# First tile's attention slots, row buffers of the third tile's norm, and the start's casts, copies and masks in a two-layer hybrid decoder on 8 cores

## The chip, the cores and the metric

The kernel runs on all 8 cores of one Trainium2 chip (trn2). Each core works alone on 4 of the 32 sequences; there is no traffic between cores. The metric is the device time in microseconds of the slowest core, the median over runs. Engines: TensorE (PE) multiplies matrices, VectorE (DVE), ScalarE (ACT) and GpSimd (POOL) do elementwise work, and SyncE (SP) issues DMAs.

## The reference

The reference is a decoder trunk of two layers on x (32, 2048, 1024) in float32. Layer 0 normalizes x, projects it, and splits the result into q, k, v and a GLU input; layer 1's mixer is a causal pooling and a gated product over chunks. Cut to what matters here:

```python
hn = rms_norm(h, mix_norm[i])
if i % 2 == 0:
    z = hn @ a_w_in[j] + a_b_in[j]                        # (B,S,1792)
    attn = sliding_window_attention(q, k, v, a_sinks[j])  # window 128, blocks of 128, sinks
    conv = conformer_conv(c, ...)   # GLU, causal depthwise conv 31, LayerNorm, silu
    h = h + jnp.concatenate([attn, conv], axis=-1) @ a_w_out[j]
else:
    z = hn @ c_w_in[j]                                    # (B,S,1536)
    pool = multiscale_pool(...); sgu = chunked_spatial_gating(...)
    h = h + jnp.concatenate([pool, sgu], axis=-1) @ c_w_out[j]
h = h + swiglu(rms_norm(h, ffn_norm[i]), ffn_w_gate[i], ffn_w_up[i], ffn_w_down[i])
...
return rms_norm(h, final_norm)
```

## The kernel before

**Tiles and phases.** A core's 4 sequences are cut into 16 tiles of 512 tokens, each four row blocks b of 128. A mixer "A" is layer 0's (attention and convolution), "C" layer 1's. `mix` lists the mixers: m = 0 is A of tile 0, m = 1 A of tile 1, m = 2 C of tile 0, m = 3 A of tile 2 (the third tile), m = 4 C of tile 1 and so on. The feed-forward of position p runs beside mixer m = p + 1. Position p = -1 has no feed-forward: it is the start, where the first tile's mixer (m = 0) runs alone.

**Slots.** Every position is 68 slots s long. Each engine's program is written by walking the same slots, and in each slot the feed-forward's work comes first and then the mixer's. The tables at the head of the file (lines 48 to 67) say in which slot a step of a mixer stands. Engines don't run in lockstep: a slot number fixes only the order of the instructions on each engine, and semaphores do the rest. TensorE has in slots 0 to 43 one feed-forward group of 8 matmuls each (gate, up), in 44 to 67 the down projection; a weight slab of 1 MB lasts four slots. Slabs of the feed-forward lie in `ringF` (5 buffers), those of the mixers in `ringM` (3 buffers).

**Attention.** A tile has 8 units p (row block b, head group). Unit p's steps are: scores on TensorE in slot `A_S[p]` (7, 11, 15, ...); in the same slot VectorE adds the mask and takes the maximum (`softmax_max`); ScalarE takes the exponentials in `A_EXP`; `A_PN`: VectorE (`softmax_norm`) and then ScalarE normalize half each; `A_PT`: TensorE turns the probabilities (`turn_p`, L696) and ScalarE copies them from PSUM; `A_V`: TensorE multiplies with the values (L712) and ScalarE evicts. From the third tile on (`pe_turns` false for m > 3) a DMA does the turn instead. The convolution has four groups in `A_CV` (22, 26, 30, 34), each 36 matmuls (L730) and one eviction on VectorE; statistics in `A_CST`, normalization in `A_CLN`; in `A_CT` TensorE turns the result for m <= 3 (L744), and ScalarE applies the silu.

**The convolution's input G.** The GLU's result is shuffled across partitions by 16 small DMAs (`shuffles`, L506). In the first tile SyncE issues them, in slot 14 (`A_SH`), after all that stands before in its queue.

**The start.** The weights lie in HBM in float32. GpSimd issues DMAs that cast them to bfloat16 on the way (`cast`, L1342): "M" 1, 0, 2 at the very start, then 3 (into `actb`), 4, 5. SyncE copies each cast slab to the scratch `wscr` in HBM (`keep_M`, `keep_F`), from which later tiles load it. GpSimd also builds the convolution's 18 weight blocks (`conv_block`, L1314) after the slots of `CVB_AT`, and SyncE copies them (`CVB_KEEP`, L1534). VectorE casts the masks (`masks`, L1060).

**The norms.** The input of a mixer is normalized by ScalarE row block by row block (`mix_row`) into a bfloat16 row buffer (`nrow`), turned (by TensorE for m <= 2, from m = 3 on by a DMA transpose that SyncE issues, `turn_m`, L1472) into `hnT_M`, and multiplied with the gain on VectorE. For m = 3, 5, ... this happens in slots 32, 33, 36, 37 (`C_ROW`) of the C mixer before. There `nrow` gives buffers 2 and 3 of `row4` by turns, so `row_free` makes blocks 2 and 3 wait for the transposes of 0 and 1. The output side of a mixer normalizes into `row4[b]` for the feed-forward (`out_row`, slots 45, 47, 49, 51 of a C mixer).

**The end.** `ffn_tail` takes the variances of the last feed-forward, GpSimd the power -1/2, and `finish` applies the final norm; SyncE stores.

## Time and profile before

| | us |
|---|---|
| median of the runs | 5316.23 |
| lowest of the runs | 5312.49 |
| profiled execution, its time | 5306.75 |
| its span (first to last instruction, slowest core) | 5305.2 |
| spans of the eight cores | 5291.2 to 5305.2 |

All views are of the profiled execution on its slowest core, core 7. Times are counted from the start of its span, so that a timeline row can be placed: the first tile's stage lasts to about 172 us, position p = 0 to about 340, p = 1 to about 540. Each later position lasts some 160 us. A row of a timeline gives the start, the length, the engine, the line of the kernel, the operation with output and input, how many were merged, and in brackets how long the engine had been idle before and what ended that.

### The profile page before, as it was taken

The numbers are of one execution on the slowest core, as the hardware profiler recorded it, in microseconds if no ns is written. First come the engines' busy times: TensorE is split into PE (matmuls) and PEld (weight loads), VectorE is DVE, ScalarE is ACT, GpSimd is POOL, SyncE is SP. The second block draws the span as 40 slices with busy tenths as digits, with TensorE's granted clock in tenths as the row PEclk, the third lists the DMA queues.
The fourth block names the chain that finished last, engine by engine and source line by source line (L and its number), as shares of the span: only waits on it lengthen the run. The fifth ranks groups of instructions, "written<-read, shape, count | busy, mean of one in ns | idle before, by whom it ended". The sixth has DMA issues, their size and how long they took to land.

```text
span 5305.2 us, 80528 instructions; the slowest of 8 cores (5291.2 to 5305.2 us)
## 1 busy us (share of the span) xinstructions
PE 5155.3 (97%) x27280; PEld 2433.9 (46%) x27280; DVE 2609.3 (49%) x4452; ACT 2012.2 (38%) x4248; POOL 508.1 (10%) x815
## 2 busy tenths in 40 slices
PE   4897999999999999999999999999999999999999
PEld 2443444444444444444444444444444444444444
DVE  4543544645545455544545545455544555445443
ACT  3532433434334343433434334343333433434321
POOL 3111100101010010100101010000100101010000
PEclk7998999999999999999999999999999999999999
DMA  9899985866658566675766657566675666657544
GB/s 212 190 241 189 230 227 165 217 186 191 209 168 235 165 198 194 193 221 161 215 189 198 206 164 227 160 199 205 186 219 167 209 196 193 207 170 217 168 134 139
DMA packets 546370, 1028.70 MB, mean 194 GB/s; under 512 B 399665, under 2 KB 400049, under 8 KB 455858
## 3 DMA queue, kind: packets, MB, share of 16 engines
q1 hardware_dynamic: 515298, 970.06, 60.6%
q0 software_dynamic: 30672, 53.50, 6.7%
q8 instruction: 228, 3.74, 0.3%
q14 instruction: 172, 1.41, 0.1%
HBM read 888.17 MB, written 83.89 MB: 183 GB/s over the span
## 4 chain that ended last, share of the span: by engine, by line
PE 92%; DMA 4%; DVE 2%; issue 1%; ACT 1%; POOL 1%; SPq 0%; DVEq 0%; ACTq 0%; POOLq 0%
PE psum L536 44%; PE psum L551 22%; PE psum L560 8%; PE psum L601 8%; PE psum L764 4%; PE psum L730 2%; DMA ringF<-wsrc 1%; PE psum L684 1%; DMA hnTM<-arena 1%; PE psum L712 1%; ACT catB L837 1%; PE psum L634 1%; DMA arena<-hnTM 0%; POOL ringF L1314 0%; DMA wscr<-ringM 0%
## 5 line engine op out<-in xcount | busy, mean ns | idle before, releaser
L536 PE MATMUL psum<-hnTF,ringF 128*128 128x512 bf16 x11264 | 2575.3, 380 | 28.5 <-DVE th L1045 28.5
L536 PEld LDWEIGHTS psum<-hnTF,ringF 128*128 128x128 bf16 x11264 | 1082.3, 98 | 1303.0 <-issue 64.4
L551 PE MATMUL psum<-ringF,actb 128*128 128x512 bf16 x5632 | 1254.9, 379 | 1.8 <-DMA ringF<-wsrc 1.8
L551 PEld LDWEIGHTS psum<-ringF,actb 128*128 128x128 bf16 x5632 | 549.3, 98 | 662.7 <-issue 4.9
L837 ACT ACTIVATE th<-psum 128x512 f32<-128x512 f32 x704 | 419.0, 595 | 931.2 <-PE psum L536 929.6
L1045 DVE SCALAR_TENSOR_TENSOR th<-th,psum 128x512 f32<-128x512 f32 x704 | 481.4, 684 | 456.4 <-ACT th L837 455.8
L1037 DVE TENSOR_TENSOR actb<-psum,th 128x512 bf16<-128x512 f32 x704 | 487.0, 692 | 413.1 <-PE psum L536 356.9
L560 PE MATMUL psum<-hnTM,ringM 128*128 128x512 bf16 x2144 | 507.2, 380 | 2.9 <-DVE hnTM L1037 2.9
L1037 DVE TENSOR_TENSOR h<-psum,h 128x512 f32<-128x512 f32 x256 | 176.9, 691 | 648.6 <-PE psum L601 648.6
L837 ACT ACTIVATE arena<-h 128x512 bf16<-128x512 f32 (+1 forms) x316 | 224.5, 710 | 498.4 <-DVE h L1037 485.6
L1306 POOL TENSOR_TENSOR stat<-stat,col_mh 128x1 f32<-128x1 f32 x320 | 198.5, 631 | 2145.6 <-DVE stat L1045 2008.2
L837 ACT ACTIVATE sqj<-h 128x512 bf16<-128x512 f32 x256 | 161.4, 631 | 540.5 <-DVE h L1045 537.0
L1045 DVE SCALAR_TENSOR_TENSOR h<-psum,h 128x512 f32<-128x512 f32 x256 | 176.7, 691 | 384.9 <-PE psum L551 384.9
L560 PEld LDWEIGHTS psum<-hnTM,ringM 128*128 128x128 bf16 x2144 | 210.0, 98 | 256.9 <-issue 5.9
L837 ACT ACTIVATE arena<-h,stat 128x1024 bf16<-128x1024 f32 x252 | 283.9, 1146 | 59.0 <-DMA hnTM<-arena 34.4
L601 PE MATMUL psum<-ringM,catA 128*128 128x512 bf16 x1024 | 264.5, 381 | 6.4 <-ACT catB L837 6.4
L601 PE MATMUL psum<-ringM,catB 128*128 128x512 bf16 x1024 | 263.5, 380 | 0.0
L764 PE MATMUL psum<-ringM,hnTM 128*128 128x512 bf16 x1024 | 241.9, 379 | 0.0
L837 ACT ACTIVATE arena<-arena,small 128x256 f32<-128x256 f32 (+1 forms) x384 | 185.8, 500 | 115.6 <-DVE small L1037 65.0
L506 POOL DMA_DIRECT2D G<-arena x240 | 130.6, 552 | 667.3 <-DVE arena L1045 661.8
L1037 DVE TENSOR_TENSOR hnTF<-hnTF,cols_s 128x1024 bf16<-128x1024 bf16 x112 | 136.9, 1222 | 74.4 <-DMA hnTF<-arena 74.4
L837 ACT ACTIVATE arena<-psum 128x512 f32<-128x512 f32 (+2 forms) x140 | 88.8, 634 | 217.1 <-PE psum L764 213.3
(123 smaller groups left out, 3354.9 us busy)
## 6 DMA issues: line engine op xcount, KB each, us to landing
ringF<-wscr SPq DMA_DIRECT2D x455, 1024.0 KB, 6.2
ringM<-wscr SPq DMA_DIRECT2D x210, 1024.0 KB, 6.6
ringF<-wscr SPq DMA_DIRECT2D x60, 768.0 KB, 5.2
h<-x SPq DMA_DIRECT2D x64, 512.0 KB, 10.5
out<-h SPq DMA_DIRECT2D x64, 512.0 KB, 7.9
wscr<-ringF SPq DMA_DIRECT2D x29, 1024.0 KB, 14.0
ringF<-wsrc POOLq DMA_DIRECT2D x25, 1024.0 KB, 18.8
ringM<-wscr SPq DMA_DIRECT2D x30, 512.0 KB, 6.0
```

The lines of the kernel that those rows point to most:

```text
L506: e.dma_start(out=G[q * 32:q * 32 + 32, i * 4:i * 4 + 4, 8:136], in_=gluS[i * 32:i * 32 + 32, :, q, :]).then_inc(d_sh if t else d_sh0, 16)
L536: i = e.matmul(bank4(s % 4), lhsT=wt[:, k, c0:c0 + 128], rhs=hnT_F[:, :, k, :], start=k == 0, stop=k == KD - 1)
L551: i = e.matmul(bank(b), lhsT=actb[:, f, b * 128:(b + 1) * 128], rhs=wt[:, f - lo, :], start=f == 0, stop=f == NF - 1)
L560: i = e.matmul(bank4(bk), lhsT=wt[:, k, c0:c0 + 128], rhs=hnT_M[:, :, k, :], start=k == 0, stop=k == KD - 1)
L601: j = e.matmul(bank(4 + i % 4), lhsT=lhs(k, b), rhs=wt[:, k, :], start=k == 0, stop=k == KD - 1)
L634: i = e.matmul(psum[:, 5, b * 128:(b + 1) * 128], lhsT=hnT_M[:, b, k, :], rhs=wt[:, k, 128:256], start=k == 0, stop=k == KD - 1)
L730: j = e.matmul(psum[:, B_CV, cc * 128:(cc + 1) * 128], lhsT=G[:, i * 4 + cc, mo:mo + 128], rhs=wt[:, k * 128:k * 128 + 128], start=mo == 0 ...
L764: i = e.matmul(bank(4 + b), lhsT=hnT_M[:, b, k, :], rhs=w5(nC(j))[:, k, :], start=k == 0, stop=k == KD - 1)
L837: act = lambda o, i, f, **kw: e.activation(out=o, in_=i, func=f, **kw)
L1037: return e.tensor_tensor(out=o, in0=a, in1=b, op=op)
L1045: return e.scalar_tensor_tensor(out=o, in0=a, scalar=s, in1=b, op0=op0, op1=op1)
L1306: e.tensor_tensor(out=v, in0=v, in1=col_mh[:], op=ALU.pow).then_inc(sem_, 1)
```

## The change

- **Slots by kind of tile.** `kind` is 0 for the first tile, 1 for the second and third (m = 1, 3), 2 for the rest. `A_PN`, `A_PT`, `A_V` and `A_CT` get a table for each. For kind 0: normalization two slots later (s + 5), turn at s + 6, values at s + 7, the convolution's turn at 44. For kind 1: turn at s + 7, values at s + 9, the convolution's turn at 44. Kind 2 is as before.
- **Row buffers.** For m = 3, 5, ... blocks 0 and 1 lie in `row4[2]` and `row4[3]`, blocks 2 and 3 in two buffers in `pp1`. The wait in `row_free` goes; in `out_row` blocks 2 and 3 of a C mixer wait for transposes 0 and 1 instead of 2 and 3.
- **Masks.** ScalarE casts them after the first tile's norm, with a semaphore of its own.
- **Casts.** After cast 1 GpSimd waits for all four blocks of the first tile's x before it issues casts 0 and 2.
- **Blocks and copies.** Convolution blocks 12 to 15 stand in slot 5 (before: 7), 16 and 17 in slot 7 (before: 11). SyncE copies slab 2 in slot 4 (before: 9) and the last two groups of blocks in slots 15 and 16, behind the shuffles; the second tile's x is loaded in slot 15 (before: 3).
- **End.** In the last position `finish` of block b - 1 follows the variance of block b.

```diff
-A_PN = tuple(s + 3 for s in A_S)
-A_V = tuple(s + 8 for s in A_S)
-A_PT = (14,) + tuple(s + 1 for s in A_V[:7])
+A_PN = (tuple(s + 5 for s in A_S), tuple(s + 3 for s in A_S), tuple(s + 3 for s in A_S))
+A_PT = (tuple(s + 6 for s in A_S), tuple(s + 7 for s in A_S), ())
+A_V = (tuple(s + 7 for s in A_S), tuple(s + 9 for s in A_S), tuple(s + 8 for s in A_S))
...
-A_CT = 42
+A_CT = (44, 44, 42)
...
-CVB_AT = {0: (0, 1, 2, 3), 2: (4, 5, 6, 7), 4: (8, 9, 10, 11), 7: (12, 13, 14, 15), 11: (16, 17)}
-CVB_KEEP = (3, 5, 8, 11, 13)
+CVB_AT = {0: (0, 1, 2, 3), 2: (4, 5, 6, 7), 4: (8, 9, 10, 11), 5: (12, 13, 14, 15), 7: (16, 17)}
+CVB_KEEP = (3, 5, 8, 15, 16)
...
+    kind = lambda m: 0 if m == 0 else 1 if pe_turns(m) else 2
...
+        rowP = [view(pp1, i * 2 * KB, 1024, BF) for i in range(2)]
...
-        nrow = lambda m, b: (rowA1[b] if m == 1 else row4[2 + b % 2] if mix[m][0] == "A" and m > 1 else row4[b])
+        nrow = lambda m, b: (rowA1[b] if m == 1 else (row4[2 + b] if b < 2 else rowP[b - 2]) if mix[m][0] == "A" and m > 1 else
+                             row4[b])
...
-                if s in A_V:
-                    values(m, t, A_V.index(s))
-                if pe_turns(m) and s in A_PT:
-                    turn_p(t, A_PT.index(s))
-                if pe_turns(m) and s in (A_CT, A_CT + 1):
-                    turn_conv(t, s - A_CT)
+                if s in A_V[kind(m)]:
+                    values(m, t, A_V[kind(m)].index(s))
+                if s in A_PT[kind(m)]:
+                    turn_p(t, A_PT[kind(m)].index(s))
+                if pe_turns(m) and 0 <= s - A_CT[kind(m)] < 2:
+                    turn_conv(t, s - A_CT[kind(m)])
...
                 if kd == "A":
                     w.wait_ge(a_sq, 4 * t + 4)
-                    if m > 1 and b >= 2:
-                        w.wait_ge(d_tM[b - 2], 16 * n_tM(m))
...
                 if kd == "C" and t + 2 < nt and b >= 2:
-                    w.wait_ge(d_tM[b], 16 * n_tM(m + 1))
+                    w.wait_ge(d_tM[b - 2], 16 * n_tM(m + 1))
...
+                    w.wait_ge(d_cst, 16)
+                    act(mask2[:], cst0[:, K_MASK:K_MASK + 512].rearrange("p (a s) -> p a s", s=256), AF.Copy).then_inc(
+                        k_mask, 1)
                     w.wait_ge(k_vec, 2)
...
+                    if p == NP_ - 1 and b > 0:
+                        finish(p, b - 1)
...
             cast("M", 1)
+            for b in range(NB):
+                w.wait_ge(d_x0[b], 16)
             cast("M", 0)
             cast("M", 2)
...
-                        if s == 3 and nt > 1:
+                        if s == 15 and nt > 1:
                             load_x(1)
-                        if s == 9:
+                        if s == 4:
                             keep_M(2)
```

The same tables are used in ScalarE's, VectorE's and SyncE's walk over the slots.

ScalarE in the first tile, from the exponentials of an odd unit (`catB,small`; even units use `arena`) to those of the next; `small` holds a unit's maxima, sums and reciprocals. Before:

```order
L837 ACTIVATE catB,small<-catB,small 128x256 x4
L837 ACTIVATE small<-small 128x4
L837 ACTIVATE pp<-catB,small 128x256 x2
L837 ACTIVATE catA<-psum 128x256
L837 ACTIVATE pp<-psum 128x1024
L837 ACTIVATE arena,small<-arena,small 128x256 x4
```

and now:

```order
L842 ACTIVATE catB,small<-catB,small 128x256 x4
L842 ACTIVATE small<-small 128x4
L842 ACTIVATE arena<-psum 128x1024
L842 ACTIVATE catA<-psum 128x256
L842 ACTIVATE pp<-catB,small 128x256 x2
L842 ACTIVATE arena,small<-arena,small 128x256 x4
```

Before, the exponentials of a unit are followed by its own normalization (`pp<-catB,small`). Now the turned copy (`arena<-psum 128x1024`) and the eviction of the values product (`catA`) of the unit before stand between them.

TensorE in the first tile around the second convolution group (`ringF,G`); before:

```order
L696 MATMUL psum<-identb,arena 128x128 x8
L730 MATMUL psum<-ringF,G 128x128 x36
L684 MATMUL psum<-kT,catA 128x256 x4
L712 MATMUL psum<-arena,vtok 64x256 x4
L696 MATMUL psum<-identb,pp 128x128 x8
```

and now:

```order
L701 MATMUL psum<-identb,arena 128x128 x8
L735 MATMUL psum<-ringF,G 128x128 x36
L717 MATMUL psum<-arena,vtok 64x256 x4
L689 MATMUL psum<-kT,catA 128x256 x4
L701 MATMUL psum<-identb,pp 128x128 x8
```

The values product (`vtok`) has moved ahead of the next scores (`kT`).

ScalarE in position p = 1 from the third tile's row 2 (h2) to the first tile's `out_row` (h0), `th` being the feed-forward's tanh; before, where one more `h0` row that waits for `d_tM3` follows:

```order
L837 ACTIVATE arena<-h2,stat 128x1024 [waits a_pow,d_tM0]
L837 ACTIVATE arena<-h2,stat 128x1024 [waits a_pow,d_tM1]
L837 ACTIVATE th1<-psum 128x512 [waits f_ev,f_mm]
L837 ACTIVATE th0<-psum 128x512 [waits f_ev,f_mm]
L837 ACTIVATE th1<-psum 128x512 [waits f_ev,f_mm]
L837 ACTIVATE arena,stat<-h0 128x512 [waits m_res,o_sq,c_cat]
L837 ACTIVATE arena,stat<-h0 128x512 [waits m_res,o_sq] x3
L837 ACTIVATE arena<-h0,stat 128x1024 [waits o_pow]
L837 ACTIVATE arena,stat<-h0 128x512 [waits m_res,o_sq] x2
L837 ACTIVATE arena<-h0,stat 128x1024 [waits o_pow]
L837 ACTIVATE arena,stat<-h0 128x512 [waits m_res,o_sq] x2
L837 ACTIVATE arena<-h0,stat 128x1024 [waits o_pow,d_tM2]
```

and now:

```order
L842 ACTIVATE pp1<-h2,stat 128x1024 [waits a_pow] x2
L842 ACTIVATE th1<-psum 128x512 [waits f_ev,f_mm]
L842 ACTIVATE th0<-psum 128x512 [waits f_ev,f_mm]
L842 ACTIVATE th1<-psum 128x512 [waits f_ev,f_mm]
L842 ACTIVATE arena,stat<-h0 128x512 [waits m_res,o_sq,c_cat]
L842 ACTIVATE arena,stat<-h0 128x512 [waits m_res,o_sq] x3
L842 ACTIVATE arena<-h0,stat 128x1024 [waits o_pow]
L842 ACTIVATE arena,stat<-h0 128x512 [waits m_res,o_sq] x2
L842 ACTIVATE arena<-h0,stat 128x1024 [waits o_pow]
L842 ACTIVATE arena,stat<-h0 128x512 [waits m_res,o_sq] x2
L842 ACTIVATE arena<-h0,stat 128x1024 [waits o_pow,d_tM0]
L842 ACTIVATE arena<-h0,stat 128x1024 [waits o_pow,d_tM1]
```

The waits for transposes (`d_tM`) have left the rows of the third tile, which now lie in `pp1`; what waits for transposes 0 and 1 is the last two `h0` rows, with three tanh and the statistics rows in front.

## Rows read from the trace of the kernel before

**Rows 1.** The page: busy time, and the DMA row of the forty slices

```profile
PE 5155.3 (97%) x27280; PEld 2433.9 (46%) x27280; DVE 2609.3 (49%) x4452; ACT 2012.2 (38%) x4248; POOL 508.1 (10%) x815
...
DMA  9899985866658566675766657566675666657544
```

**Rows 2.** TensorE's waits from 0 to 172 us: total, times, longest

```profile
PE psum L730 <- DMA G<-arena: 17.5, 1, 17.5
```

**Rows 3.** TensorE's waits from 172 us to the end: total, times, longest

```profile
PE psum L536 <- DVE th L1045: 28.5, 1, 28.5
...
PE psum L712 <- ACT arena L837: 4.0, 2, 2.0
PE psum L744 <- DVE hnTM L1042: 3.8, 2, 1.9
```

**Rows 4.** The timeline of all engines from 425 to 505 us

```profile
441.08 12.25 PE L536 MATMUL psum<-hnTF,ringF 128*128 128x512 bf16 x56
...
465.06 1.85 SPq L1426 DMA_DIRECT2D ringF<-wscr  x1
471.89 1.15 ACT L837 ACTIVATE arena<-h,stat 128x1024 bf16<-128x1024 f32 x1 [26.50 <-DMA hnTM<-arena]
473.12 14.23 SPq L1472 DMA_TRANSPOSE hnTM<-arena  x2
480.99 1.15 ACT L837 ACTIVATE arena<-h,stat 128x1024 bf16<-128x1024 f32 x1 [7.94 <-DMA hnTM<-arena]
...
483.56 3.57 PE L536 MATMUL psum<-hnTF,ringF 128*128 128x512 bf16 x8 [28.50 <-DVE th L1045]
```

**Rows 5.** The DMA transposes of line 1472 from 430 to 500 us

```profile
L1472 SPq DMA_TRANSPOSE hnTM<-arena x4: 5140/8079/18068, 438.9 to 482.2; - x4
...
DMA to landing us min/median/max: 7.1/24.1/34.6
```

**Rows 6.** The feed-forward's slab loads (line 1426), 430 to 520 us

```profile
DMA to landing us min/median/max: 5.8/9.8/22.5
```

**Rows 7.** The timeline of the first tile, one attention unit

```profile
104.11 1.22 DVE L1037 TENSOR_TENSOR arena<-psum,mask 128x1024 f32<-128x1024 f32 x1
...
107.28 0.51 ACT L837 ACTIVATE arena<-arena,small 128x256 f32<-128x256 f32 x1 [0.86 <-DVE small L1037]
...
109.56 0.16 DVE L1037 TENSOR_TENSOR small<-small 128x4 f32<-128x4 f32 x1 [2.38 <-ACT small L837]
...
110.89 0.91 ACT L837 ACTIVATE arena<-arena,small 128x256 bf16<-128x256 f32 x2 [1.43 <-DVE arena L1041]
111.31 1.22 DVE L1037 TENSOR_TENSOR catB<-psum,mask 128x1024 f32<-128x1024 f32 x1
...
113.33 1.02 ACT L837 ACTIVATE arena<-psum 128x1024 bf16<-128x1024 bf16 x1 [1.25 <-PE psum L696]
```

**Rows 8.** The timeline of the first tile, TensorE and SyncE

```profile
50.93 5.30 PE L560 MATMUL psum<-hnTM,actb 128*128 128x512 bf16 x16 [3.88 <-DMA actb<-wsrc]
...
87.05 10.63 SPq L506 DMA_DIRECT2D G<-arena  x16
...
99.67 3.73 PE L730 MATMUL psum<-ringF,G 128*128 128x128 bf16 x36 [17.49 <-DMA G<-arena]
...
144.26 1.87 PE L601 MATMUL psum<-ringM,catA 128*128 128x512 bf16 x4 [1.69 <-ACT catB L837]
```

**Rows 9.** DMA issues by line, 0 to 175 us: size, median us to landing

```profile
actb<-wsrc POOLq DMA_DIRECT2D x1, 1024.0 KB, 29.7
wscr<-actb SPq DMA_DIRECT2D x1, 1024.0 KB, 10.2
```

**Rows 10.** The timeline of the first tile, GpSimd's blocks and VectorE

```profile
24.71 23.52 POOL L1314 TENSOR_TENSOR ringF<-actb 128x1024 bf16<-128x1024 f32 x12 [2.96 <-DMA actb<-cvs]
...
49.02 7.52 DVE L1045 SCALAR_TENSOR_TENSOR small<-small,nsink 128x4 f32<-128x4 f32 x1
```

**Rows 11.** The timeline of the end

```profile
5294.22 4.87 DVE L1045 SCALAR_TENSOR_TENSOR h<-h,stat,gfin 128x1024 f32<-128x1024 f32 x4
```

More of the change, by code:

```diff
@@ L351, in build @@
         d_sh0 = sem("d_sh0")
+        k_mask = sem("k_mask")
         d_out = [sem("d_out%d" % i) for i in range(NB)]
@@ L949, in mix_a @@
                     j.then_inc(a_pa, 1)
-                if s in A_V:
-                    p = A_V.index(s)
+                if s in A_V[kind(m)]:
+                    p = A_V[kind(m)].index(s)
                     b, gp = divmod(p, 2)
@@ L955, in mix_a @@
                         AF.Copy).then_inc(ea_o, 1)
-                if pe_turns(m) and s in A_PT:
-                    p = A_PT.index(s)
+                if s in A_PT[kind(m)]:
+                    p = A_PT[kind(m)].index(s)
                     w.wait_ge(a_t, 8 * t + p + 1)
@@ L963, in mix_a @@
                 if pe_turns(m):
-                    if s in (A_CT, A_CT + 1):
+                    hf = s - A_CT[kind(m)]
+                    if 0 <= hf < 2:
                         w.wait_ge(a_pa, 8 * t + 8)
-                        w.wait_ge(a_lt, 2 * t + s - A_CT + 1)
+                        w.wait_ge(a_lt, 2 * t + hf + 1)
                         v = bankb(B_CV).rearrange("p (c q n) -> p c q n", q=NPH, n=128)
                         for c in range(2):
-                            silu(t, 2 * (s - A_CT) + c, v[:, c, :, :])
+                            silu(t, 2 * hf + c, v[:, c, :, :])
                 elif s in A_CAT:
@@ L1058, in constants @@
                 i.then_inc(k_vec, 1)
-            def masks():
-                w.wait_ge(d_cst, 16)
-                e.tensor_copy(out=mask2[:], in_=cst0[:, K_MASK:K_MASK + 512].rearrange("p (a s) -> p a s", s=256)).then_inc(
-                    k_vec, 1)
             def ffn_slot(p, s):
@@ L1297, in vector @@
                     ffn_tail(p)
-            for b in range(NB):
-                finish(NP_ - 1, b)
+            finish(NP_ - 1, NB - 1)
         def gpsimd(e):
@@ L1482, in mix_a @@
                 if not pe_turns(m):
-                    if s in A_PN:
-                        p = A_PN.index(s)
+                    if s in A_PN[2]:
+                        p = A_PN[2].index(s)
                         w.wait_ge(a_pa, 8 * t + p + 1)
```

13 lines of the change are left out of this document (6 added, 7 removed).

## Prediction

> **What bounds the kernel now.** I read the share of busy time first: TensorE is busy 97% of the span [rows 1], so only the 150 us in which it stands still can be won, and no engine is worth relieving for its own sake. The DMA row of the same page shows that the 16 DMA engines are full (eights and nines) in the first seven of forty slices and at five to seven tenths from there on. Then TensorE's waits, split at 172 us, where the first tile's own stage ends and the feed-forward begins. Before it, beside the first norm and many short waits in the attention chain, there is one of 17.5 us for the shuffled convolution input G [rows 2]. After it one wait stands out: 28.5 us at one place, put down to VectorE [rows 3]. The others there that the change touches are four of some 2 us each: two for turned probabilities, two for the normalized convolution. The timeline around the long wait names the real cause [rows 4]: ScalarE stood still for 26.50 us and then again until 480.99 before it could write normalized rows 2 and 3 of the third tile, because they go into the buffers of rows 0 and 1, whose DMA transposes had not been read out. Its feed-forward tanh stood behind that; VectorE and TensorE behind the tanh. The four transposes took up to 34.6 us from issue to landing [rows 5].
>
> So two places matter: the first tile (0 to 172 us) and the third tile's norm (438 to 490 us).
>
> **The third tile's norm.** Rows 2 and 3 now go to `pp1`, and ScalarE no longer waits there. TensorE, which finished the first output-projection group at about 455.1, goes straight on: 28.5 us gone. The matmul group after the wait also took 3.57 instead of 1.9 us, since the granted clock had fallen to its low level (1.2 GHz) in the wait; with the next group I count 2.5 us for this.
>
> What is late next? (a) The wait has moved, not gone: rows 2 and 3 of the second norm (the feed-forward's, slots 49 and 51) must now wait for transposes 0 and 1. A group of eight matmuls takes 1.73 us (56 in 12.25, less the overlap) [rows 4]. From slot 42 to slot 52 stand ten feed-forward groups, seven output-projection groups and three turns of 0.45: 30.8 us, so slot 52 comes at 485.9. Transposes 0 and 1 had landed at 471.9 and 481.0 by then: no wait, with 1 to 4 us to spare. (b) The weight slab of slots 52 to 55 is issued at 465.06 by SyncE, behind transposes 0 and 1, as before. The slowest slab load of this stretch landed after 22.5 us [rows 6]; if that was this one, 487.6, a wait of 1.7, taken as 2. (c) Slab 31, for slot 56 (487.9 + 4 x 1.3 + 0.4 = 493.5), is behind transposes 2 and 3 in SyncE's queue. These took 14.23 us to issue; issued back to back after 466.9 they end at 481 at the earliest, and at 487.4 as before if it is the draining of the DMA rings that holds the issue. With 9.8 us to land that is 490.8 to 497.2, a wait of 0 to 3.7; I take 2. Sum: 28.5 + 2.5 - 2 - 2 = **-27**. Bounds: -31 (no new wait) and -9 (rival 1).
>
> **The slots of tiles 2 and 3.** With the values product one slot later than before, TensorE has a feed-forward group (1.73 us) more in front of it; the two waits of 2.0 us for the turned probabilities [rows 3] go, but for 0.3, and with each a group at the low clock (1.7). The convolution's turn moves from slots 42 and 43 to 44 and 45: its waits of 1.9 go too [rows 3]; the wait of its second half for the silu behind the table load grows by 0.4. That is 1.7 + 1.7 + 1.5 = 4.9 us a tile. In tile 3 it counts in full: -5. In tile 2 I count nothing: it comes before the landings of (b) and (c), which are bound to the DMA queues, full from 190 to 490 us, so that TensorE would only wait longer there. Bounds 0 and -10.
>
> **The first tile.** x no longer shares the DMA engines with casts 0 and 2, but these start about 14 us later. Their slabs are then no earlier than before; I put slab 3 (the second half of the GLU weights, for which TensorE waited until 50.93 [rows 8]) at 48.5, as load_x(1), 2 MB, is out of its way. Bounds 45 and 54. The mask cast costs ScalarE half of the 1.15 us that twice its size takes [rows 4], ahead of its first eviction, while TensorE is still at the first projection; nothing else is queued behind it there, and without that cover it would be 0.6 us.
>
> The G chain is cured: in SyncE's queue the shuffles, issued from 87.05 on, stood behind five copies of the convolution's blocks, the copy of slab 3 to HBM and the second tile's x; now x and two of the block copies come behind them. The copy of slab 3, issued at 48.6 and landing in 10.2 us as before [rows 9], is done by then, and the GLU itself at 63.8 (below: its last pair of groups, eviction and product); so the shuffles go out from 64 on, take 10.63 us to issue and 2 to land, and G is there at 77, not at 99.67 [rows 8].
>
> But the new slots stretch the attention chain. Before, one of the eight units (block, head group) takes 7.20 us (VectorE's mask additions at 104.11 and 111.31 [rows 7]): maximum 3.17 on VectorE, exponentials 2.28 on ScalarE, normalization 1.33 and the convolution's eviction; ScalarE's share of the normalization, the turn and the values product lie beside the next unit. In the new order VectorE takes the maximum of unit p+1 before the normalization of unit p, ScalarE puts the exponentials of p+1 before the turned probabilities of p, and TensorE puts the values product of p before the scores of p+2. Each engine is in order, so this is one ring: maximum 3.17, normalization 1.33, ScalarE's half 0.91, exponentials 2.28, turned copy 1.02, values product and scores at the low clock 1.2 = 9.9 us per unit [rows 7]. From the fourth unit on a convolution group stands between turn and values product: 3.73 us at the low clock [rows 8], 1.4 more than what it lies beside, nothing at the high one. I take 11.0.
>
> From slab 3 at 48.5: two GLU groups 5.3, unit 0's exponentials free at 54, second pair of groups, unit 1's mask addition at 56.5; then 10.75 (the GLU's tail), 10.0, 11.4 and three times 11.0 bring unit 7's to 121.7. The first convolution stands at 83.7, so G hardly makes it wait. From there to the output projection: maximum, normalization of 6, exponentials of 7, statistics, normalization of 7, turn, values, table load, both silus: 22.3. The sum is 144.0, against 144.26 before [rows 8]: **0**. The 17.5 us for G are spent on a slower ring. Bounds: -8 (clock high, slab at 45) and +7.5 (slab at 54, clock low throughout).
>
> On GpSimd the convolution's blocks run 16 in a row now, not 12 and 4. The row shows what this does to VectorE: a 128x4 operation that takes 0.16 us lasted 7.52, until four blocks of 1.9 were over [rows 10]. I let it end with the run, at 51.4 (20 + 16 x 1.96), before the exponentials of unit 0. The Trainium skill (SBUF — State Buffer, Who interferes with whom) has it that a VectorE instruction with two SBUF inputs and a GpSimd one that reads SBUF exclude each other for the whole instruction, whoever comes first. By that rule VectorE would lose one block, 1.9 us, wherever the run ends; by the row it loses what is left of the run. Here, 51.0 against 51.4: the same sum; it would be 4.6 us apart if the run started as late as before, at 24.71.
>
> **The tail.** Final norms are mixed with the variances: two operations of 0.16 come between the four of 1.22 [rows 11]. +0.4.
>
> **Sum.** -27 - 5 + 0 + 0.4 = -31.6, on the profiled execution's span of 5305.2 and time of 5306.75. Another core, whose long wait was shorter, then ends last; I give 0.6 for that: -31. The median of the runs is 9.5 above the profiled time, so I subtract from the median: 5316.2 - 31 = **5285**.
>
> **Rivals.**
> 1. The DMA queues take the gain back (13%). For it: they are full, and one transpose took 18.07 us to issue. If transposes 2 and 3 each take that: 466.9 + 36.1 + 9.8 = 512.8, 19.3 us behind slot 56 instead of 2: -31 + 17.3, 5302. Against: those two took 14.23 together, as the casts drained.
> 2. The first tile keeps its 7.2 us ring (8%): if what I call one ring overlaps, the first convolution at 83.7 instead of 99.67 moves all by 16: 5269. Against it is the order of the instructions.
> 3. The first tile gets slower (12%): slab 3 at 54, low clock, and the copy of slab 3 as slow as the slab's own transfer, 29.7 us [rows 9]: 48.6 + 29.7 + 13 = 91.3 for G, 7.6 after TensorE comes to it at 83.7. Together +15, 5300. Against: the copy took 10.2.
> 4. Slower than before (5%): transposes 2 and 3 issue in 18.07 each, and slab 31 then takes as long as the slowest transfer here, 34.6: 466.9 + 36.1 + 34.6 = 537.6, a wait of 44 at slot 56: -31 + 42, 5327. It decides from a landing after 526.5 on.
>
> That the third tile's rows don't free ScalarE can hardly be: no wait stands in front of them in the new order.
>
> **How the numbers follow.** The forecast (62%) is 5285, with 5276 to 5293 from its own bounds. To reach eight in ten I go to half of rival 2 and include rivals 1 and 3: 5268 to 5303. Two per cent is 106 us, about what a measurement of this kernel can tell from no change; no case comes near it, since TensorE's idle time is 150 us in all and the start can't be empty of it. Within 2%: 98%; 1% on either side.
>
> **What would show it.** Right: no wait over 5 us on TensorE between 440 and 500 us; short waits for weight slabs near 487 and 493 instead; mask additions of the first tile 10 to 11.4 us apart, TensorE at G without a wait, output projection at 144 +- 8; in tiles 2 and 3 no 2 us wait at the first values product. Wrong: a wait of 10 us or more at slots 49 to 56 (rivals 1, 4), or mask additions 7 us apart (rival 2).

## The result and the profile after

The changed kernel's median is 5307.56 us; that of the kernel before, in runs taken beside it, 5318.18. The ratio is 0.9983, with a 95% interval from 0.9975 to 0.9991: 9 us faster (5 to 13), where 31 were forecast. 5307.56 also lies above the stated range of 5268 to 5303. The profiled execution has a slowest span of 5304.6 us, on core 5 (the other cores 5285.7 to 5303.3), against 5305.2 on core 7 before.

The page of the profile after, busy time and the DMA row of the forty slices, for [rows 1]:

```profile
PE 5158.5 (97%) x27280; PEld 2433.6 (46%) x27280; DVE 2605.4 (49%) x4451; ACT 2012.0 (38%) x4249; POOL 505.7 (10%) x815
...
DMA  9799985756657566675756657566665767657533
```

The long wait of [rows 3] is gone. TensorE's waits of the changed kernel, from 172 us to the end (line, what it waited for: total, times, longest):

```profile
PE psum L556 <- DMA ringF<-wscr: 12.8, 2, 11.6
PE psum L735 <- DMA G<-arena: 8.2, 4, 5.1
...
PE psum L556 <- DMA ringF<-wsrc: 5.5, 2, 3.9
PE psum L541 <- DMA ringF<-wscr: 4.0, 1, 4.0
PE psum L717 <- ACT arena L842: 2.2, 4, 0.9
```

In its place stand waits for weight slabs, 12.8 us at line 556 and 4.0 at line 541: 16.8 us on this core in the place of 28.5. The two of 2.0 for the turned probabilities have become four of 0.6 on the mean.

TensorE's waits of the changed kernel from 0 to 172 us:

```profile
PE psum L701 <- ACT pp L842: 20.8, 4, 5.7
PE psum L701 <- ACT arena L842: 20.6, 4, 5.7
PE psum L565 <- DMA actb<-wsrc: 8.3, 1, 8.3
```

The wait for G of [rows 2] (17.5) has gone, and TensorE waits 41.4 us at the turn of the probabilities (line 701), where it had waited 19.0 before (line 696 there).

To see where the time went, I read the same four points on all eight cores of each kernel: the first matmul of the first tile's output projection, the first feed-forward matmul of position 1, that of its slot 42 (around the third tile's norm), and the first of position 2. The table has their means over the eight cores of one profiled execution, with the mean span; the ratio is that of the timed runs. In r3's executions one half of the cores ran at a lower granted clock (0.96 against 0.99 in the profiled one), so its row reads cores 4 to 7 alone and gives no ratio.

| kernel | output projection | position 1 | its slot 42 | position 2 | span | ratio to before, 95% |
|---|---|---|---|---|---|---|
| before | 143.2 | 354.0 | 479.4 | 536.9 | 5299.0 | |
| changed | 150.7 | 361.9 | 462.1 | 533.9 | 5297.3 | 0.9983 [0.9975, 0.9991] |
| r1_rows_only | 144.2 | 354.3 | 454.8 | 515.3 | 5280.3 | 0.9949 [0.9918, 0.9981] |
| r2_no_x_wait | 147.2 | 356.8 | 457.1 | 526.6 | 5289.5 | 0.9953 [0.9917, 0.9989] |
| r3_old_slots (cores 4 to 7) | 128.2 | 339.1 | 439.3 | 505.1 | 5264.9 | |
| r4_late_turns | 148.6 | 361.1 | 461.2 | 535.5 | 5297.3 | 0.9959 [0.9916, 1.0002] |
| r5_kind1_old | 148.8 | 359.6 | 460.2 | 527.2 | 5290.6 | 0.9978 [0.9965, 0.9990] |
| r6_old_slots_no_wait | 127.4 | 340.7 | 440.9 | 511.8 | 5273.3 | 0.9933 [0.9914, 0.9953] |
| r7_slots0_only | 158.1 | 369.0 | 496.6 | 553.9 | 5318.8 | 1.0019 [0.9998, 1.0040] |
| r8_fewer_casts | 148.1 | 361.3 | 461.5 | 516.8 | 5280.8 | 0.9963 [0.9950, 0.9977] |
| r9_combined | 128.1 | 341.1 | 441.4 | 496.7 | 5265.3 | 0.9919 [0.9890, 0.9947] |
| r10_combined_split | 131.1 | 343.6 | 443.7 | 499.0 | 5265.8 | 0.9926 [0.9894, 0.9957] |
| r11_before_fewer_casts | 145.5 | 357.7 | 477.4 | 534.9 | 5300.5 | 0.9979 [0.9960, 0.9998] |
| r12_r6_kind1_old | 127.7 | 341.0 | 441.2 | 514.4 | 5279.5 | 0.9945 [0.9928, 0.9962] |

Three steps can be read off the first two lines: the changed kernel loses 7.5 us in the first tile, is 17.3 ahead at slot 42 of position 1, where the stall was, and has only 3.0 of them left 70 us later. One profiled execution of a kernel can differ from another by some microseconds, and this holds for the points too, though each is a mean of eight cores. Four kernels have the changed first tile and the wait for x (changed, r4, r5, r8): their output projections stand at 150.7, 148.6, 148.8 and 148.1. Three have the first tile of before (before, r1, r11): 143.2, 144.2 and 145.5. So the loss in the first tile is some 5 us on these means, and 7.5 is the largest reading that they allow. Differences of 2 or 3 us between two rows are not for arguing. The ratios of r1, r2 and r4 come from one chip on which the kernel before varied more than elsewhere, hence their wide intervals.

### The profile page after: what moved, and what is told of

It is laid out like the page before. It is cut to its first block, busy times and chain, and to the rows that moved or that the text cites. A ratio compares the mean times of both kernels' runs of the same rounds, so it can differ in the third digit from the quotient of the medians.

```text
span 5304.6 us, 80504 instructions; the slowest of 8 cores (5285.7 to 5304.6 us)
## 1 busy us (share of the span) xinstructions
PE 5158.5 (97%) x27280; PEld 2433.6 (46%) x27280; DVE 2605.4 (49%) x4451; ACT 2012.0 (38%) x4249; POOL 505.7 (10%) x815
## 4 chain that ended last, share of the span: by engine, by line
PE 89%; DMA 4%; DVE 2%; ACT 1%; issue 1%; SPq 1%; POOL 0%; DVEq 0%; ACTq 0%; POOLq 0%
PE psum L541 43%; PE psum L556 20%; PE psum L565 9%; PE psum L606 8%; PE psum L769 4%; PE psum L735 3%; DMA ringF<-wsrc 1%; DMA arena<-hnTM 1%; ACT catB L842 1%; SPq L1476 1%; DMA ringF<-wscr 1%; DMA actb<-wsrc 1%; PE psum L689 1%; PE psum L717 1%; PE psum L639 1%
## 5 line engine op out<-in xcount | busy, mean ns | idle before, releaser
L556 PE MATMUL psum<-ringF,actb 128*128 128x512 bf16 x5632 | 1259.9, 380 | 18.3 <-DMA ringF<-wscr 12.8
L842 ACT ACTIVATE arena<-h 128x512 bf16<-128x512 f32 (+1 forms) x288 | 195.1, 677 | 485.6 <-DVE h L1044 476.0
L842 ACT ACTIVATE arena<-h,stat 128x1024 bf16<-128x1024 f32 x224 | 253.2, 1146 | 24.9 <-POOL stat L1308 24.0
```

The source lines that it names most:

```text
L556: i = e.matmul(bank(b), lhsT=actb[:, f, b * 128:(b + 1) * 128], rhs=wt[:, f - lo, :], start=f == 0, stop=f == NF - 1)
L842: act = lambda o, i, f, **kw: e.activation(out=o, in_=i, func=f, **kw)
```

## The experiments

**r1_rows_only.** The kernel before with only the row buffers: `nrow`, `row_free` and `out_row` as in the change.

```diff
-                    if m > 1 and b >= 2:
-                        w.wait_ge(d_tM[b - 2], 16 * n_tM(m))
...
-                    w.wait_ge(d_tM[b], 16 * n_tM(m + 1))
+                    w.wait_ge(d_tM[b - 2], 16 * n_tM(m + 1))
```

> The kernel before with the four row buffers alone. Theory Q (in position 1 the DMA queues are the bound; the stall at the third norm was where they caught up): the stall of 21 to 28 us goes, but TensorE waits 10 to 15 us for the weight slabs of slots 52 to 67 and 3 to 5 us for one of position 2; net 8 to 14 us faster than before, 5302 to 5308. Theory P (the prediction's): slab waits of 4 us together, 25 to 29 us faster, near 5289.

Position 2 starts 21.6 us earlier than before, and the mean span is 18.7 shorter. From 440 to 560 us TensorE waits once, here on core 7:

```profile
PE psum L538 <- DMA ringF<-wscr: 6.4, 1, 6.4
```

Theory Q, which I had formed from the profile after, said 8 to 14 us faster, and theory P 25 to 29. The profiles lie between them, the ratio's interval (10 to 44 us faster) takes in both; but there is no wait of 10 to 15 us in position 1. On the eight cores TensorE's waits for these slabs, from slot 52 on and at the first slab of position 2, add up to 0 to 10.3 us, 4.5 on the mean: that is what the forecast had (4), and theory Q's 13 to 20 did not come. So the row buffers do alone most of what was forecast of them, and more than the whole change gives (mean span over the timed executions 5282.5, against 5294.9 for the changed kernel).

**r2_no_x_wait.** The changed kernel without GpSimd's wait for x.

```diff
-            for b in range(NB):
-                w.wait_ge(d_x0[b], 16)
             cast("M", 0)
```

> The changed kernel without GpSimd's wait for x before casts 0 and 2. Theory Q: TensorE reaches the second half of the GLU weights 4 to 6 us earlier (near 51 instead of 56), the output projection of the first tile at 145 to 147 instead of 148 to 154; of these 5 us at most half is left at the end, as the queues of positions 0 and 1 bound what follows: 0 to 3 us faster than the changed kernel. Rival: the wait is not what made that slab late; it stays at 55 to 57 and the time is the same.

TensorE comes to the second half of the GLU weights at 52.6 to 54.4 us on the eight cores (55.4 to 59.4 in the changed kernel, 49.7 to 51.4 before). The output projection is 3.5 us earlier, as expected; but position 2 starts 7.3 earlier: the gain grew instead of shrinking. The size of the wait's cost is not settled by this pair. The five kernels with the wait (changed, r3, r4, r5, r8) come to that slab at 57.2, 55.4, 55.4, 55.8 and 55.6 on the mean of their cores, the four without it and with the same order of blocks (r2, r6, r9, r12) at 53.4, 54.3, 54.9 and 55.1: 1.5 us apart on the mean, not 3.8.

**r3_old_slots.** The changed kernel with the first tile's attention slots of before.

```diff
-A_PN = (tuple(s + 5 for s in A_S), tuple(s + 3 for s in A_S), tuple(s + 3 for s in A_S))
-A_PT = (tuple(s + 6 for s in A_S), tuple(s + 7 for s in A_S), ())
-A_V = (tuple(s + 7 for s in A_S), tuple(s + 9 for s in A_S), tuple(s + 8 for s in A_S))
+A_PN = (tuple(s + 3 for s in A_S), tuple(s + 3 for s in A_S), tuple(s + 3 for s in A_S))
+A_PT = ((14,) + tuple(s + 9 for s in A_S[:7]), tuple(s + 7 for s in A_S), ())
+A_V = (tuple(s + 8 for s in A_S), tuple(s + 9 for s in A_S), tuple(s + 8 for s in A_S))
...
-A_CT = (44, 44, 42)
+A_CT = (42, 44, 42)
```

> The changed kernel with the first tile's attention slots of before (kind 0 alone). If the one-unit ring is what the new slots cost: mask additions 7 to 8.5 us apart where a convolution group doesn't stand between, output projection at 133 to 140 instead of 150. If the wait for G comes back or the unit is bound by something else: 147 or later. At the end theory Q leaves less than half of a gain of 12 us (5 at most faster than the changed kernel), theory P all of it.

The output projection comes 22.5 us earlier than in the changed kernel, and the span of cores 4 to 7 is 32 shorter. That execution was the shortest of its kind: over seven executions read in the same way the mean span is 5270.5, against 5294.9 over the changed kernel's 14, so 24 shorter. Nothing was taken back either way. Theory Q's "less than half" fell here.

**r4_late_turns.** The changed kernel with SyncE issuing the third tile's transposes 2 and 3 later.

```diff
-                    if s in C_ROW:
-                        turn_m(m + 1, C_ROW.index(s))
+                    turns = C_ROW if t else C_ROW[:2] + (45, 46)
+                    if s in turns:
+                        turn_m(m + 1, turns.index(s))
```

> The changed kernel with SyncE issuing transposes 2 and 3 of the third tile in slots 45 and 46, behind the slab loads of slots 40 and 44 instead of ahead of them. If it is the order in SyncE's queue: the wait of 7 to 12 us at slot 56 shrinks to 0 to 3 and 5 to 10 us are left at the end. If it is the volume on the DMA engines (theory Q): the waits move to later slabs or to the gain of the turned blocks, and the time stays within 3 us of the changed kernel.

The timeline of its core 5, SyncE and TensorE:

```profile
470.97 5.46 SPq L1430 DMA_DIRECT2D ringF<-wscr  x3
476.53 29.18 SPq L1476 DMA_TRANSPOSE hnTM<-pp  x2
```

```profile
527.58 7.13 PE L556 MATMUL psum<-ringF,actb 128*128 128x512 bf16 x24 [13.29 <-DMA ringF<-wscr]
...
541.63 3.48 PE L541 MATMUL psum<-hnTF,ringF 128*128 128x512 bf16 x8 [6.92 <-DMA ringF<-wscr]
```

The loads did go first, and the slab of slot 56 was in time. The transposes then took 29.18 us to issue, and the next slab behind them was 13.29 late. The wait had moved; position 2 starts 1.6 later. It isn't the order in the queue.

**r5_kind1_old.** The changed kernel with the slots of the second and third tile as before (turn at s + 9, values at s + 8, the convolution's turn at 42).

```diff
-A_PT = (tuple(s + 6 for s in A_S), tuple(s + 7 for s in A_S), ())
-A_V = (tuple(s + 7 for s in A_S), tuple(s + 9 for s in A_S), tuple(s + 8 for s in A_S))
+A_PT = (tuple(s + 6 for s in A_S), (14,) + tuple(s + 9 for s in A_S[:7]), ())
+A_V = (tuple(s + 7 for s in A_S), tuple(s + 8 for s in A_S), tuple(s + 8 for s in A_S))
...
-A_CT = (44, 44, 42)
+A_CT = (44, 42, 42)
```

> The changed kernel with the attention slots of the second and third tile as before (kind 1 alone). Theory V (from 180 to 520 us the DMA engines are full, and position 2 starts when some 112 MB have been moved, whatever TensorE does before): the short waits of 2 us at the first values product and the convolution's turn come back, TensorE is 3 us later inside position 0, but position 2 starts at the same 532 to 536, and the end is 0 to 5 us later than the changed kernel (third tile alone). Rival: the new slots themselves delay what the DMA queues carry; position 2 then starts 5 us or more earlier than in the changed kernel.

Position 2 starts 6.7 us earlier than in the changed kernel, which is the rival's sign; but its first tile, the same program, was 1.9 faster by chance, the ratios are the same within their intervals, and r12 below tests it again and finds the opposite sign. In the third tile the new slots are worth 2.8 us (the stretch from group 12 of position 2 to position 3 takes 137.0 before, 136.7 here, 134.2 in the changed kernel).

**r6_old_slots_no_wait.** r3 and r2 together.

> The changed kernel with the first tile's attention slots of before and without GpSimd's wait for x. Output projection at 124 to 128 (old slots alone gave 128, the wait 3.5), position 2 from 495 to 505, cores of an undisturbed die 5253 to 5263, 40 us or more faster than before. If the DMA volume took a gain at the start back, it would stay above 5285.

The output projection is at 127.4, as expected. The timeline of its core 5, VectorE's mask additions and TensorE:

```profile
86.74 1.23 DVE L1044 TENSOR_TENSOR arena<-psum,mask 128x1024 f32<-128x1024 f32 x1
...
93.94 1.21 DVE L1044 TENSOR_TENSOR catB<-psum,mask 128x1024 f32<-128x1024 f32 x1
```

```profile
495.17 21.79 PE L556 MATMUL psum<-ringF,actb 128*128 128x512 bf16 x88 [14.05 <-DMA ringF<-wscr]
```

The additions are 7.20 us apart, as in [rows 7]. But position 2 starts at 511.8, not at 495 to 505: of the 16.8 us that the first tile is ahead of r1, 3.5 are left there, behind slab waits of up to 16 us. This one is the absorption that theory Q spoke of. The span missed too: 5273.3, where 5253 to 5263 was expected.

**r7_slots0_only.** The kernel before with the first tile's new slots (A_PN at s + 5, A_PT at s + 6, A_V at s + 7, A_CT at 44), the masks on ScalarE and the changed end; nothing else.

> The kernel before with the first tile's new slots (with the mask cast on ScalarE and the changed end, which should weigh nothing), while G, the copies and the x load stay as they were. If the ring is the cost: mask additions 9.5 to 11 us apart after G, output projection 10 to 20 us later than before, 153 to 165; the stall at the third norm absorbs part, 5320 to 5335. If the new slots cost only together with the early G: output projection within 3 us of before, 5316.

VectorE's mask additions and TensorE in its first tile, on core 1:

```profile
104.73 1.23 DVE L1046 TENSOR_TENSOR arena<-psum,mask 128x1024 f32<-128x1024 f32 x1
...
115.29 1.23 DVE L1046 TENSOR_TENSOR catB<-psum,mask 128x1024 f32<-128x1024 f32 x1
```

```profile
158.35 1.87 PE L606 MATMUL psum<-ringM,catA 128*128 128x512 bf16 x4 [1.69 <-ACT catB L842]
```

10.56 us a unit with the old G as well: the ring is a matter of the slots alone. The output projection is 14.9 later, and the end too (span +19.8; the ratio leaves 1 us faster to 21 slower).

**r8_fewer_casts.** The changed kernel with two of the five casts ahead left to position 2.

```diff
-    ahead = (0, 3, 7, 8, 12) if nt > 1 else tuple(range(17))
+    ahead = (0, 3, 12) if nt > 1 else tuple(range(17))
```

> The changed kernel with two of the five weight slabs that are cast ahead in position 1 cast in position 2 instead, where they are used: the same work in all, 2 MB less ahead of position 2. Theory V: the slab waits at slots 52 to 67 of position 1 shrink from 10 to 13 us to 0 to 6 and position 2 starts 6 to 10 us earlier; what position 2 then waits for its own casts may take some of it back. Rival (latency of the queue, not volume): position 2 starts within 3 us of the changed kernel.

The casts that fall out are those of slots 42 and 51, issued in the changed kernel at 462.25 and 490.37. On none of the eight cores does TensorE wait between 440 and 520 us any more, and position 2 starts 17.1 us earlier, twice what I had expected. In the same place SyncE's transposes 2 and 3, which took 18.77 us to issue on core 5 of the changed kernel (15.8 to 24.7 on the eight cores), take 7.5 to 11.8; on core 6

```profile
472.53 8.16 SPq L1476 DMA_TRANSPOSE hnTM<-pp  x2
```

**r9_combined.** r6 and r8 together.

> The changed kernel with the first tile's slots of before, without GpSimd's wait for x, and with two casts moved from position 1 to position 2. Theory V: the 22 us won in the first tile were mostly eaten by the slab wait of 14 us in position 1 (position 2 at 511.8 against 515.3 of the row buffers alone); with 2 MB less that wait is 0 to 5 us, position 2 starts from 493 to 502, spans near 5258, 45 to 55 us faster than before. If the queues' latency and not their volume makes the wait, it stays over 8 us and position 2 starts after 507.

Position 2 starts at 496.7, as much ahead of r8 (20.1) as the output projection is (20.0). A part comes back later in position 2, where the two casts now are; TensorE's waits from 560 to 720 us on its core 1:

```profile
PE psum L556 <- DMA ringF<-wsrc: 9.0, 1, 9.0
PE psum L541 <- DMA ringF<-wsrc: 2.2, 1, 2.2
```

The mean span is 5265.3 instead of 5258. At a ratio of 0.9919 (28 to 58 us faster than before) this is faster than both kernels.

**r10_combined_split.** r9 with the convolution's blocks in the slots of before.

```diff
-CVB_AT = {0: (0, 1, 2, 3), 2: (4, 5, 6, 7), 4: (8, 9, 10, 11), 5: (12, 13, 14, 15), 7: (16, 17)}
+CVB_AT = {0: (0, 1, 2, 3), 2: (4, 5, 6, 7), 4: (8, 9, 10, 11), 7: (12, 13, 14, 15), 11: (16, 17)}
```

> r9_combined with the convolution's blocks 12 to 17 where they stood before (slots 7 and 11; the copies stay behind the shuffles). If the run of 16 blocks costs VectorE time that decides: the second mask addition comes 1 to 3 us earlier than in r9_combined and the output projection too. Rival: VectorE meets the blocks in either order, nothing moves by more than 1 us.

Both expectations missed: the output projection is 3.0 later. TensorE comes to the second half of the GLU weights at 57.7 on the mean, against 54.9 in r9, so the loss is there before VectorE's additions. What differs in GpSimd's queue is a further cast of a weight slab, issued at 48.24 between the blocks (core 0), where r9 has it behind the 16 blocks at 57.52. That this cast holds up the slab is a guess that no run isolates. By the end of the span the two kernels are equal.

**r11_before_fewer_casts.** The edit of r8 in the kernel before.

> The kernel before with two casts moved from position 1 to position 2 alone. Theory V says that the transposes of the third tile's norm are slow because the DMA engines are full: the stall of 21 to 28 us at the norm shrinks to 8 to 18 us, and position 2 starts 8 to 15 us earlier. Rival (the transposes' own cost): the stall stays within 3 us of before and the time is the same.

Its stall on core 0 and what GpSimd and SyncE issued there:

```profile
PE psum L536 <- DVE th L1045: 23.2, 1, 23.2
```

```profile
449.32 0.70 POOL L1342 DMA_DIRECT2D wscr<-wsrc  x1 [8.65 <-DMA ringM<-wsrc]
```

```profile
441.51 26.74 SPq L1472 DMA_TRANSPOSE hnTM<-arena  x2
```

On this core the stall hardly moves (24.4 before), but it is the exception: over the eight cores it is 16.6 to 23.2 us, 19.2 on the mean, against 24.8 before, and position 1 takes 177.2 us instead of 182.9. That is 5.6 us less of stall, between the two expectations: a part of the stall comes from the casts beside the transposes, but most of it is there without these two. The run is not as sharp as it was meant to be, since the last cast ahead stands at 449.32, so what fell out came after transposes 0 and 1 were in the queue. The end is earlier as well: the ratio says 1 to 21 us faster, and the mean span of the timed executions is 5298.2 against 5306.8 for the kernel before on the same chip. The table's +1.5 compares two chips and should not be read.

**r12_r6_kind1_old.** r6 with the slots of the second and third tile as before.

> The changed kernel with all attention slots of before and without the wait for x: what is left of the change is the row buffers, the early G, the block and mask edits and the end. It differs from r6_old_slots_no_wait in the slots of the second and third tile alone. If those slots are what lets TensorE run into the full DMA queues earlier: the slab wait of 14 us in position 1 falls below 10 and position 2 starts at 502 to 507, with spans of 5265 to 5272. Rival: the early start alone does it; the wait stays from 12 to 16 us, position 2 at 509 to 514, and the end is 0 to 4 us later than there, for the third tile's slots.

The rival was right on the wait and on position 2, but not on the end: the span is 6.2 us longer than r6's (5279.5 against 5273.3), where it had said 0 to 4. On core 7, TensorE's longest waits are

```profile
479.87 2.72 PE L556 MATMUL psum<-ringF,actb 128*128 128x512 bf16 x6 [4.01 <-DMA ringF<-wscr]
...
496.42 21.82 PE L556 MATMUL psum<-ringF,actb 128*128 128x512 bf16 x88 [8.37 <-DMA ringF<-wscr]
...
522.50 3.47 PE L541 MATMUL psum<-hnTF,ringF 128*128 128x512 bf16 x8 [4.26 <-DMA ringF<-wscr]
```

(12.4 and 4.3 us in all). Position 2 starts at 514.4, where r1's starts too (515.3), though the first tile is 16.5 ahead: here the earlier start wins nothing at position 2 while the five casts stand in position 1. How much it wins differs from run to run, as r6 keeps 3.5 us and r3, in its shortest execution, 10.2.

## Why the prediction was wrong, point by point

**The third tile's norm: right in mechanism, and in size where it stands alone.** One reading ahead of it was off: the DMA row of [rows 1] has eights and nines in the first six slices, not in seven, and fours to eights from there on; nothing in the sum rests on it. ScalarE writes rows 2 and 3 of the third tile at once, on core 5 of the changed kernel:

```profile
453.26 2.18 ACT L842 ACTIVATE pp<-h,stat 128x1024 bf16<-128x1024 f32 x2
```

The forecast for core 7, the one with the longest stall, was -27. The mean stall of the eight cores before was 24.8, so for the mean core the same sum reads -24.8 - 2.5 + 4 = -23. Position 1 took 182.9 us before and 161.0 in r1 (515.3 - 354.3): -21.9. The wait moved to the last two rows of the output norm cost nothing, as forecast.

**The slab behind the transposes: the term that was mis-sized.** The forecast gave "a wait of 0 to 3.7; I take 2" to the slab of slot 56 and 2 to the one before. SyncE and TensorE in the changed kernel, core 5:

```profile
475.72 18.77 SPq L1476 DMA_TRANSPOSE hnTM<-pp  x2
494.58 1.62 SPq L1430 DMA_DIRECT2D ringF<-wscr  x3
```

```profile
494.95 1.46 PE L556 MATMUL psum<-ringF,actb 128*128 128x512 bf16 x6 [1.23 <-DMA ringF<-wscr]
...
512.31 21.26 PE L556 MATMUL psum<-ringF,actb 128*128 128x512 bf16 x88 [11.57 <-DMA ringF<-wscr]
...
537.60 3.30 PE L541 MATMUL psum<-hnTF,ringF 128*128 128x512 bf16 x8 [4.03 <-DMA ringF<-wscr]
```

With everything here 8 us later than the forecast had it (the first output-projection group, in slot 41, at 461.14, not 453.17), the transposes ended at 494.5, which is 486.5 on the forecast's clock: inside its 481 to 487.4. What failed is the time to land, for which I took the median of a stretch with the stall in it, 9.8 [rows 6]: here it was 512.31 - 494.58 = 17.7. And a third wait, of 4.03 at the first slab of position 2, was not in the sum at all. The slab waits were 16.8 us instead of 4 on this core, 13.7 on the mean of the eight. Position 1 took 172.0 us (533.9 - 361.9), 10.9 less than before and 11.0 more than in r1.

The absence of the stall is not what lengthened them. r1 has no stall either, and there the term held (4.5 us on the mean). SyncE in r1, core 7:

```profile
472.87 14.76 SPq L1472 DMA_TRANSPOSE hnTM<-pp  x2
487.72 1.46 SPq L1426 DMA_DIRECT2D ringF<-wscr  x3
```

The three slabs behind these transposes landed after 7.1, 12.5 and 18.3 us, and TensorE waited for none of them before position 2; the three of the changed kernel took 17.5, 21.6 and 25.5. So the step that failed is this: the forecast priced the slab wait as if only the row buffers had changed, with a landing time of the kernel before, and beside the rest of the change the same slabs land later.

r8 shows what can take these waits away: with the casts of 462.25 and 490.37 out of position 1 they are gone on all eight cores, and the position takes 155.5 us (516.8 - 361.3). It is the transfers of this stretch, then, and not the order in SyncE's queue (r4). It does not tell why the changed kernel waits and r1 does not, since r1 has the same five casts. From 440 to 500 us the DMA engines are full in both (share 1.09 and 1.05), and still move 174 GB/s in the changed kernel and 192 in r1. In the kernel before they have some room there, at a share of 0.89, so the long stall had been a time in which transfers caught up, but only for the 4.5 us that r1 shows. The rival that I had given 13% (the queues take the gain back, 5302) named this mechanism, though its price rested on the issue of the transposes alone.

**The first tile: 0 forecast, +7.5 in the profiled execution, at the edge of the bounds (-8 to +7.5), some 5 over the runs with the same first tile.** The ring was right. VectorE in the changed kernel, core 5:

```profile
44.93 9.34 DVE L1052 SCALAR_TENSOR_TENSOR arena<-arena 128x512 bf16<-128x512 f32 x1 [3.41 <-ACT arena L842]
54.20 1.21 DVE L1044 TENSOR_TENSOR arena<-psum,mask 128x1024 f32<-128x1024 f32 x1
...
63.16 1.22 DVE L1044 TENSOR_TENSOR catB<-psum,mask 128x1024 f32<-128x1024 f32 x1
...
94.31 1.22 DVE L1044 TENSOR_TENSOR arena<-psum,mask 128x1024 f32<-128x1024 f32 x1
...
105.07 1.23 DVE L1044 TENSOR_TENSOR catB<-psum,mask 128x1024 f32<-128x1024 f32 x1
...
125.96 1.23 DVE L1044 TENSOR_TENSOR catB<-psum,mask 128x1024 f32<-128x1024 f32 x1
```

10.76 us a unit here (forecast 11.0); from unit 1 to unit 7 62.8 instead of 65.2; and from there to the output projection (148.26) 22.3, as forecast. r7 and r3 confirm the ring from both sides. What failed is its start: "slab 3 ... at 48.5", bounds 45 and 54. TensorE on core 5:

```profile
56.18 5.09 PE L565 MATMUL psum<-hnTM,actb 128*128 128x512 bf16 x16 [8.27 <-DMA actb<-wsrc]
```

7.7 later than forecast, on the eight cores 55.4 to 59.4, all outside the bounds. r2 gives 3.8 us of the mean to the wait for x (57.2 against 53.4), though over all runs it is nearer 1.5 (see r2 above). At least 2.8 against the kernel before (50.6) are there without that wait, so that taking the second tile's x out of the way bought nothing that shows. A part of the change that the forecast left out of this sum stands in that place: SyncE now copies slab 2, 1 MB, ahead of that slab's landing (issued at 39.72 in r2, core 0) and not behind (48.45 in the kernel before, core 0). No run takes that edit alone, so its share stays open. My argument that the slab is "then no earlier than before" and still 2.4 earlier for x contradicted itself; I should have kept the first half. Unit 1's addition at 63.16 stood at 56.5 in the forecast; 6.7 - 2.4 = 4.3 is the whole difference from 144.0 to 148.26 on this core.

**Position 0: a cost that the forecast didn't have.** The new slots of the second tile won 3.1 us up to slot 43 (120.0 for 123.1), and by the start of position 1 they were gone: the gap, 7.1 at the start of position 0 and 4.0 at its slot 43, is 7.9 there. "In tile 2 I count nothing" was right. But the 7 us of the first tile also delay the casts, which wait for a free buffer. Granted clock, DMA share and GB/s stand last in these rows of core 5, 150 to 200 us, of the kernel before:

```profile
150.00:200.00 50.00, 45.50 (x275) 23.32 (x274) 22.69 (x30) 20.82 (x33) 6.44 (x13) 0.97 0.59 175
```

of the changed one:

```profile
150.00:200.00 50.00, 45.42 (x269) 23.25 (x268) 20.82 (x30) 22.47 (x38) 5.71 (x12) 0.95 0.47 137
```

and of r6:

```profile
150.00:200.00 50.00, 49.38 (x271) 23.69 (x270) 22.86 (x31) 18.45 (x34) 2.26 (x3) 0.98 0.76 191
```

It is the last stretch in which the DMA engines are not full; the changed kernel moves 1.9 MB less in it than the one before ((175 - 137) x 50 us), and until some 520 us there is no room to make that good (its DMA share from 200 to 500 us is 1.04). That this is why 6 us at the output projection (150.7 against r1's 144.2) are 18.6 at position 2 fits r2, r3 and r8, but is argued from them, not isolated. And it isn't the whole: an earlier start than r1's won little or nothing (r6, r12), a later one cost more than its delay. Why it goes so unevenly stays open.

**The third tile's slots** were worth 2.8 us, not 5. **The tail** took 127.3 us from the start of the last feed-forward to the end, against 127.0: +0.3, forecast 0.4.

**Sum.** Mean over the cores: first tile +7.5, position 0 +0.4 (361.9 - 354.0 less 7.5), position 1 -10.9, the rest of the span +1.3, together -1.7 in the profiled executions, and 9 us in the timed runs; forecast 0, 0, -27 and -4. Against the rivals: the second (5269) needed the old ring, which the change itself gave up; r6 shows that the early G with the old slots is worth just the 16 us that it spoke of (127.4 against 143.2). The third (5300, "the first tile gets slower") happened by half, through the slab, while G was never late.

## What to carry to other kernels

Where the DMA queues are full, a landing time read in the kernel before is not a constant: it held with one part of the change (slab waits of 4.5 us for 4) and not with all of them (13.7). So before a stall is priced as a gain, ask what the queues owe at that point, and time the part that removes it alone. Software pipelining by slots pays only if it takes something out of the ring: here it put VectorE's, ScalarE's and TensorE's steps of one unit one behind another, 10.8 us where 7.2 had done. When a change has several parts, one part can be worth more than all: here the row buffers alone give more than the whole, and undoing two other parts and moving two casts gives 43 us over the kernel before.

## What the runs showed of the hardware

**A VectorE instruction beside GpSimd's blocks.** GpSimd in the changed kernel, core 5:

```profile
20.71 29.94 POOL L1316 TENSOR_TENSOR ringF<-actb 128x1024 bf16<-128x1024 f32 x16
...
51.43 4.62 POOL L1316 TENSOR_TENSOR ringF<-actb 128x1024 bf16<-128x1024 f32 x2
```

VectorE's instruction issued at 44.93 (above), with two inputs in SBUF and 1.1 us long elsewhere, lasted until 54.27: past the end of the run at 50.65 and into the next one. All eight cores show it, 8.2 to 11.5 us, and on all eight it ends 2.84 us after GpSimd's second run has begun. In r2 the same instruction, in the middle of a run of 16 blocks from 26.06 to 57.77, took

```profile
44.60 1.14 DVE L1052 SCALAR_TENSOR_TENSOR arena<-arena 128x512 bf16<-128x512 f32 x1 [3.41 <-ACT arena L842]
```

On r2's eight cores it took 1.14 to 2.36 us, so at most 1.3 more than alone, within the one block of 1.9 that the prediction worked out by the rule of the Trainium skill (SBUF — State Buffer, Who interferes with whom), by which the two engines exclude each other for one instruction. In the changed kernel the loss is neither one block nor what is left of the run, so neither reading of the prediction holds for both. What separates the two cases is the wait for x: with it (changed, r3, r4, r5, r8) the instruction took 7.1 to 11.5 us on all 40 cores, without it (r2, r6, r9, r12) 1.1 to 2.9 on all 32. With the wait GpSimd's run of 16 starts near 21 us, without it near 25. By what the wait does this the runs don't tell. It costs little here: the output projection is at 128.2 in r3 and at 127.4 in r6, which differ in the wait alone.

**Transposes by DMA.** The Trainium skill (Advanced Engine Details and Errata, X-Bar Transpose (TRN2)) calls them as fast as regular DMAs. The traces differ where the engines are full. These are DMA issues of the changed kernel, core 5, from 430 to 500 us, with the size in KB and the median us from issue to landing (a transpose here moves 256 KB):

```profile
ringF<-wscr SPq DMA_DIRECT2D x5, 1024.0 KB, 19.4
...
hnTM<-arena SPq DMA_TRANSPOSE x2, 33.8
hnTM<-pp SPq DMA_TRANSPOSE x2, 19.5
```

A quarter of the bytes took as long to land or longer; how much of that was spent behind other transfers the view doesn't say. Two transposes kept SyncE's queue for 18.77 us in the changed kernel, 29.18 in r4 and 8.16 in r8, where three loads of up to 1 MB took 5.46 (r4) to issue. The 29.18 followed right on those three loads, so a part of it may belong to them; that was not tried.
